# The first third of a feed-forward layer, walked as cells of weight block and column block

## The diff under test

The first third of the first feed-forward layer is no longer walked weight block by weight block. A list of 15 cells, each a weight block with a column block, gives the order: (0,0), (0,1), (1,0), (1,1), (0,2), (1,2), (2,0), (2,1), (2,2), then column block 3 with weight blocks 0, 1 and 2, and column block 4 likewise. The squares of a column block stand ahead of a whole cell in ScalarE's program, and its sum stands behind that cell in TensorE's, no longer between units. The cells (0,0) and (0,1) run with the feature chunk k as the outer loop over four PSUM banks; the other cells keep the old unit order. Weight blocks 0 and 1 arrive in two halves by k (rows of the reduction), where before block 0 came in two halves by column and block 1 whole. The queues alternate: each first half of a weight block waits for an early quarter of x, the quarters of x wait for halves of weights, column block 3 of x waits for weight block 2. Three small constants move from ScalarE's queue to the end of SyncE's loads, and the gains get a semaphore of their own.

```diff
@@ -80,26 +80,42 @@
             yield ("fold", nxt, s)
+CELLS = [(0, 0), (0, 1), (1, 0), (1, 1), (0, 2), (1, 2), (2, 0), (2, 1), (2, 2)] + [(b, s) for s in (3, 4) for b in range(3)]
+SUMS = {(0, 0): 1, (1, 0): 2, (1, 2): 3, (2, 1): 4}
+def first_steps():
+    yield ("sq", "f1", 0)
+    yield ("nrm", "f1", 0)
+    for cell in CELLS:
+        if cell in SUMS:
+            yield ("sq", "f1", SUMS[cell])
+        if cell == (2, 3):
+            yield ("kvsq",)
+        if cell == (0, 4):
+            yield ("kvn",)
+        yield ("cell",) + cell
+        if cell in SUMS:
+            yield ("nrm", "f1", SUMS[cell])
+        yield ("gate",) + cell
 def ffn_steps(f):
     order = ORDER_A if f == 1 else ORDER_B
     nxt = "mi" if f == 1 else "fin"
     for ti, (j0, kh) in enumerate(THIRDS):
-        for bi in range(kh // 2):
-            for i, s in enumerate(order):
-                if f == 1 and (ti, bi) == (0, 0):
-                    if i == 0:
-                        yield ("sq", "f1", 0)
-                        yield ("nrm", "f1", 0)
-                for u in range(4):
-                    if f == 1 and (ti, bi) == (0, 0) and i < 4 and u == (0 if i else 2):
-                        yield ("sq", "f1", i + 1)
-                        yield ("nrm", "f1", i + 1)
-                    yield ("in", ti, bi, s, u)
-                if f == 2 and (ti, bi, i) == (0, 0, 0):
-                    yield ("nrm", "f2", 0)
-            if f == 1 and (ti, bi) == (0, 1):
-                yield ("kvn",)
+        if f == 1 and ti == 0:
+            for step in first_steps():
+                yield step
+        else:
+            for bi in range(kh // 2):
+                for i, s in enumerate(order):
+                    for u in range(4):
+                        yield ("in", ti, bi, s, u)
+                    if f == 2 and (ti, bi, i) == (0, 0, 0):
+                        yield ("nrm", "f2", 0)
         if ti < 2:
             for s in order:
                 for o in range(8):
...
@@ -412,7 +429,8 @@
             return ps[banks.next(pe, 8, freed_by, key)]
         def ones_sum(key, n):
-            b = take(("nrm",) + key, act_ln)
+            b = ps[banks.take(pe, 0, act_ln, ("nrm",) + key)] if key == ("f1", 1) else take(("nrm",) + key, act_ln)
             pe.wait_ge(const_made, "ones")
             for k in range(8):
                 if k % 2 == 0:
...
@@ -437,10 +455,9 @@
             b = take(key, freed_by)
             n = NS[s]
-            if blk == 0 and col < 256:
-                pe.wait_ge(w0_in, "half")
-            else:
-                pe.wait_ge(w_in[blk % 4], blk)
+            if blk < 2:
+                pe.wait_ge(wh_in[blk], "half")
+            pe.wait_ge(w_in[blk % 4], blk)
             for k in range(n_k):
                 if normed and k % 2 == 0:
                     pe.wait_ge(h_made, normed + (k // 2,))
...
@@ -453,6 +470,28 @@
             kh = THIRDS[ti][1]
             pe.wait_ge(dve_out, ("u", f, ti, kh - 1, s))
             unit(("fo", f, ti, s, o), dve_out, B_OUT[f, ti, o // 4], (o % 4) * 128, U, s, n_k=kh)
+        def wide_cell(s):
+            keys = [("gu"[u % 2], 1, 0, u // 2, s) for u in range(4)]
+            bs = [take(key, dve_out if u % 2 else act_out) for u, key in enumerate(keys)]
+            n = NS[s]
+            for k in range(8):
+                if k == 0:
+                    pe.wait_ge(wh_in[0], "half")
+                elif k == 4:
+                    pe.wait_ge(w_in[0], 0)
+                if k % 2 == 0:
+                    pe.wait_ge(h_made, ("f1", s, k // 2))
+                for u in range(4):
+                    ins = t.matmul(bs[u][:, 0:n], lhsT=wsl[0][:, k * 512 + u * 128:k * 512 + (u + 1) * 128],
+                                   rhs=hT[:, k, C0[s]:C0[s] + n], start=(k == 0), stop=(k == 7))
+                    if k == 7:
+                        ins.then_inc(*group.mark(keys[u]))
+        def cell(bi, s):
+            for u in range(4):
+                unit(("gu"[u % 2], 1, 0, bi * 2 + u // 2, s), dve_out if u % 2 else act_out, B_IN[1, 0, bi], u * 128, hT, s, ("f1", s))
         def memory_keys():
             for c in range(8):
...
@@ -482,6 +521,11 @@
             for step in ffn_steps(f):
                 if step[0] == "nrm":
                     norm_sum(*step[1:])
+                elif step[0] == "cell":
+                    if step[1] == 0 and step[2] < 2:
+                        wide_cell(step[2])
+                    else:
+                        cell(*step[1:])
                 elif step[0] == "kvn":
                     ones_sum(("kv",), 256)
                 elif step[0] == "xk":
...
@@ -647,14 +691,22 @@
             act.wait_ge(act_ln, nk)
             a.activation(out=r[:, 0:n], in_=r[:, 0:n], func=AF.Exp, scale=-0.5).then_inc(*rstd_made.mark(key))
+        def gate(f, ti, jl, s):
+            key = ("g", f, ti, jl, s)
+            n = NS[s]
+            i = sgs.next(act, 2, dve_out, ("u", f, ti, jl, s))
+            act.wait_ge(group, key)
+            a.activation(out=sg[i][:, 0:n], in_=bank(key)[:, 0:n], func=AF.Silu).then_inc(*act_out.mark(key))
         def ffn(f):
             for step in ffn_steps(f):
                 if step[0] == "sq":
                     square_sub(*step[1:])
                 elif step[0] == "nrm":
                     root(step[1:], NS[step[2]])
+                elif step[0] == "kvsq":
+                    squares(("kv",), memT, 256, lambda o: (mem_in, "mem"))
                 elif step[0] == "kvn":
-                    squares(("kv",), memT, 256, lambda o: (mem_in, "mem"))
                     root(("kv",), 256)
                 elif step[0] == "xk":
                     for c in range(8):
...
@@ -666,16 +718,11 @@
                             copy_out(Vst[:, mc * 1024 + cb * 512:mc * 1024 + (cb + 1) * 512], bank(("v", mc, cb))[:, :], ("v", mc, cb))
                 elif step[0] == "in":
                     _, ti, bi, s, u = step
-                    first = f == 1 and (ti, bi) == (0, 0)
-                    if u % 2 or (first and u == 0):
-                        continue
-                    for jl in ((0, 1) if first else (bi * 2 + u // 2,)):
-                        key = ("g", f, ti, jl, s)
-                        n = NS[s]
-                        i = sgs.next(act, 2, dve_out, ("u", f, ti, jl, s))
-                        act.wait_ge(group, key)
-                        a.activation(out=sg[i][:, 0:n], in_=bank(key)[:, 0:n], func=AF.Silu).then_inc(*act_out.mark(key))
+                    if u % 2 == 0:
+                        gate(f, ti, bi * 2 + u // 2, s)
+                elif step[0] == "gate":
+                    for u in range(2):
+                        gate(1, 0, step[1] * 2 + u, step[2])
         def conv_gate(s, j):
             n = NS[s]
...
@@ -784,9 +831,7 @@
                     act.wait_ge(group, ("ss", i))
                     a.activation(out=ETs[i % 2], in_=bank(("ss", i))[:, 0:64], func=AF.Exp, scale=1.0 / 16.0).then_inc(*act_out.mark(("ss", i)))
-        for o_, i_ in ((gains[:], gains_d.rearrange("p (g k) -> p g k", g=6)), (psc[:], psc_d[:, :]), (cw[:], cw_d[:, :]),
-                       (invc[:], c_invc[:, :])):
-            a.dma_start(out=o_, in_=i_).then_inc(*init_in.mark("init"))
+        a.dma_start(out=gains[:], in_=gains_d.rearrange("p (g k) -> p g k", g=6)).then_inc(*gains_in.mark("gains"))
         ffn(1)
         act.wait_ge(kv_st, "kv")
...
@@ -858,6 +903,20 @@
             dve.wait_ge(h_made, (stage, s, 3))
             v.tensor_tensor(out=xs[s][:, o, :], in0=bank(key)[:, 0:n], in1=xs[s][:, o, :],
                             op=ALU.add).then_inc(*dve_out.mark(key))
+        def gated(f, ti, jl, s):
+            key = ("u", f, ti, jl, s)
+            c0, n = C0[s], NS[s]
+            dve.wait_ge(group, key)
+            dve.wait_ge(act_out, ("g", f, ti, jl, s))
+            if ti:
+                dve.wait_ge(group, ("fo", f, ti - 1, s, 7))
+            elif f == 2:
+                dve.wait_ge(group, ("sc", s, 3, 1))
+                if s == 0:
+                    dve.wait_ge(group, ("ss", 15))
+            v.tensor_tensor(out=U[:, jl, c0:c0 + n], in0=bank(key)[:, 0:n], in1=sg[sgs.index.get(key, 0)][:, 0:n],
+                            op=ALU.mult).then_inc(*dve_out.mark(key))
         def ffn(f):
             for step in ffn_steps(f):
...
@@ -1101,14 +1150,14 @@
             g.dma_start(out=Vb[i % 2], in_=cv_d[i * 128:(i + 1) * 128, :]).then_inc(*v_in[i % 2].mark(i))
-        half = [ap.rearrange("p (k c) -> p k c", k=8) for ap in (wsl[0][:, :], wts_d[0:128, :])]
-        g.dma_start(out=half[0][:, :, 0:256], in_=half[1][:, :, 0:256]).then_inc(*w0_in.mark("half"))
-        pool.wait_ge(x_in[0, 1], (0, 1))
-        g.dma_start(out=half[0][:, :, 256:512], in_=half[1][:, :, 256:512]).then_inc(*w_in[0].mark(0))
-        sent[0] = 1
-        pool.wait_ge(x_in[3, 1], (3, 1))
-        fetch(1)
-        pool.wait_ge(x_in[4, 3], (4, 3))
+        for b in range(2):
```

(33 more changed lines are left out.)

## The program it belongs to

```python
def _rms(x, g):
    xf = x.astype(jnp.float32)
    y = xf * lax.rsqrt(jnp.mean(xf * xf, axis=-1, keepdims=True) + EPS)
    return (y * g.astype(jnp.float32)).astype(x.dtype)

def _swiglu_half(x, g, w_in, w_out):
    h = _rms(x, g)
    gate, up = jnp.split(h @ w_in, 2, axis=-1)
    return x + 0.5 * ((jax.nn.silu(gate) * up) @ w_out)

def _layer(x, pos0, pool_hist, conv_hist, mem_k, mem_v, lw):
    ...
    x = _swiglu_half(x, g_ffn1, w_ffn1_in, w_ffn1_out)      # D_MODEL 1024, D_FF 2816
    z = _rms(x, g_mix) @ w_mix_in
    ...                                                     # windowed means, causal convolution
    x = x + jnp.concatenate([p, cb * yc], axis=-1) @ w_mix_out
    x = _cross_attn(x, g_xq, w_xq, w_xo, mem_k, mem_v)      # 4 heads, 256 memory tokens
    x = _swiglu_half(x, g_ffn2, w_ffn2_in, w_ffn2_out)
    return x, new_pool, new_conv
```

## Where the time went without the edit

| what | value |
|---|---|
| time, median of 3 runs | 1404.14 us (1403.99 to 1405.45) |
| profiled execution, its own time | 1405.19 us |
| profiled execution, span of the slowest core (core 7) | 1403.7 us (all cores: 1398.0 to 1403.7) |
| TensorE busy | 1361.1 us, 97% of the span |
| VectorE, ScalarE, GpSimd busy | 597.5, 375.9, 44.4 us |
| unit matmuls on hT (ps from hT and a weight slot) | 4800, mean 348 ns, idle before them 4.8 us |
| matmuls of the sums (ps from sq and ones) | 56, mean 375 ns, idle before them 19.5 us |
| TensorE busy, first of 40 slices | 4 tenths; 9 tenths in all but the last of the others |
| DMA | 89.75 MB, 64 GB/s over the span; 9 tenths and 8 tenths busy in the first two slices |

### One profiled run, no edit

One profiled execution on the slowest core, in us unless ns is written; L12 is line 12 of the kernel. 1 busy time (PEld: TensorE's weight loads), 2 busy tenths in 40 slices (PEclk: granted clock), 3 DMA queues, 4 the chain that ended last, 5 costly groups with the idle time before them and its releaser, 6 DMA issues.

```text
span 1403.7 us, 21378 instructions; the slowest of 8 cores (1398.0 to 1403.7 us)
## 1 busy us (share of the span) xinstructions
PE 1361.1 (97%) x7834; PEld 725.6 (52%) x7834; DVE 597.5 (43%) x1078; ACT 375.9 (27%) x719; POOL 44.4 (3%) x86
## 2 busy tenths in 40 slices
PE   4999999999999999999999999999999999999996
PEld 1455555555555555555555555555555555555553
DVE  2523522234222278876772257722432224322276
ACT  4631021100111134444334555411011110011132
POOL 0000000000000000000001111000000000000000
PEclk9999999999999999999999999999999999999998
DMA  9822172210811303003715788311131120311023
GB/s 230 172 43 41 18 134 45 47 31 1 150 31 34 57 17 61 17 1 60 123 31 93 128 148 139 58 24 30 31 61 30 31 55 6 61 30 31 1 104 152
DMA packets 21716, 89.75 MB, mean 64 GB/s; under 512 B 3824, under 2 KB 7024, under 8 KB 15728
## 3 DMA queue, kind: packets, MB, share of 16 engines
q0 software_dynamic: 13600, 66.20, 28.2%
q1 hardware_dynamic: 7440, 22.12, 4.6%
q10 hardware_dynamic: 576, 0.07, 0.0%
HBM read 142.97 MB, written 11.60 MB: 110 GB/s over the span
## 4 chain that ended last, share of the span: by engine, by line
PE 86%; DMA 5%; DVE 4%; ACT 2%; issue 2%; DVEq 0%; SPq 0%; POOL 0%; ACTq 0%; POOLq 0%
PE ps L447 82%; DMA Z<-cv 2%; DMA wsl<-wts 2%; DVE hT L819 1%; DVE xT L819 1%; ACT sq L631 1%; DVE xT L851 1%; DMA xT<-x 1%; PE ps L551 1%; PE ps L540 1%; PE ps L427 0%; PE ps L476 0%; PE ps L582 0%; PE ps L532 0%; ACT rstd L648 0%
## 5 line engine op out<-in xcount | busy, mean ns | idle before, releaser
L447 PE MATMUL ps<-hT,wsl 128*128 128x440 bf16 (+1 forms) x4800 | 896.5, 348 | 4.8 <-DVE hT L819 4.3
L447 PEld LDWEIGHTS ps<-hT,wsl 128*128 128x128 bf16 x4800 | 468.7, 98 | 419.2 <-issue 12.2
L447 PE MATMUL ps<-U,wsl 128*128 128x440 bf16 (+1 forms) x2080 | 387.3, 348 | 0.0
L902 DVE TENSOR_TENSOR U<-ps,sg 128x440 bf16<-128x440 f32 (+1 forms) x220 | 133.9, 611 | 477.2 <-PE ps L447 476.6
L447 PEld LDWEIGHTS ps<-U,wsl 128*128 128x128 bf16 x2080 | 204.0, 98 | 180.0 <-issue 2.0
L678 ACT ACTIVATE sg<-ps 128x440 f32<-128x440 f32 (+1 forms) x220 | 117.2, 534 | 599.3 <-PE ps L447 595.7
L851 DVE SCALAR_TENSOR_TENSOR xT<-ps,xT 128x440 f32<-128x440 f32 (+1 forms) x240 | 143.8, 610 | 130.4 <-PE ps L447 129.3
L819 DVE SCALAR_TENSOR_TENSOR hT<-xT,gains_sb,rstd 128x440 bf16<-128x440 f32 (+1 forms) x160 | 95.2, 666 | 59.8 <-ACT rstd L648 59.8
L631 ACT ACTIVATE sq<-xT 128x880 bf16<-128x880 f32 (+1 forms) x100 | 89.3, 922 | 106.1 <-DVE xT L851 59.1
L1090 POOL DMA_DIRECT2D wsl<-wts x47 | 24.9, 530 | 1083.6 <-PE ps L447 903.0
L859 DVE TENSOR_TENSOR xT<-ps,xT 128x440 f32<-128x440 f32 (+1 forms) x80 | 46.0, 605 | 14.5 <-PE ps L447 14.1
(11 more groups left out here) (68 smaller groups left out, 346.5 us busy)
## 6 DMA issues: line engine op xcount, KB each, us to landing
wsl<-wts POOLq DMA_DIRECT2D x43, 1024.0 KB, 10.0
Z<-ck POOLq DMA_DIRECT2D x16, 512.0 KB, 7.1
Z<-cv POOLq DMA_DIRECT2D x16, 512.0 KB, 9.7
xT<-x SPq DMA_DIRECT2D x16, 440.0 KB, 12.0
y<-xT SPq DMA_DIRECT2D x8, 880.0 KB, 3.6
wsl<-wts POOLq DMA_DIRECT2D x4, 768.0 KB, 9.7
xT<-x SPq DMA_DIRECT2D x4, 416.0 KB, 6.8
y<-xT SPq DMA_DIRECT2D x4, 416.0 KB, 2.5
```

The lines of the kernel that those rows point to most:

```text
L447: ins = t.matmul(b[:, 0:n], lhsT=wsl[blk % 4][:, k * 512 + col:k * 512 + col + 128], rhs=rhs[:, k, C0[s]:C0[s] + n], start=(k == 0), stop= ...
L902: v.tensor_tensor(out=U[:, jl, c0:c0 + n], in0=bank(key)[:, 0:n], in1=sg[sgs.index.get(key, 0)][:, 0:n], op=ALU.mult).then_inc(*dve_out.ma ...
```

## Expected

The start bounds the kernel, felt only through the first third's end: from 31 us, fourteen cells and the sums end about 119 us, 10 us earlier, some 9.5 with low clock; 1394.5 us forecast, range 1389.5 to 1400.

## Measured

Change in run time: +0.19%.

The changed kernel takes 1407.78 us at the median, beside 1404.55 us of the kernel before in the same comparison: a ratio of 1.0019 (95% interval 1.0010 to 1.0027). The changed kernel is slower by about 0.2%, where 0.7% faster was forecast. The profiled execution has a span of 1406.2 us on its slowest core, core 5; the others lie between 1397.5 and 1405.4 us. Profiles of before are of core 7.

A forecast was written before the change was run, and what follows sets the result against it.

The forecast's parts named there:

- The start and the pace: First third on TensorE: second cell starts near 31 us, and a cell of 32 matmuls takes 5.9 us at full pace.
- Its sum: End of first third: fourteen cells of 5.9 us, three sums of 1.5 us, 1 us for the memory's; about 119 us.
- the 1 us that it allowed for the low clock: First cells of the first third: a lower clock takes 1 us back, leaving a gain of some 9.5 us.
- The step that failed: First third after the second cell's start near 31 us: cells and sums add up to the end without waits, 10 us earlier.
- The other side: Transfers at the start: halves waiting for one another land block 1 12 us later; 1405 us; within 0.2% had 0.05.

## Afterwards

### Why the prediction was wrong

**The main cause.** The changed kernel makes VectorE work off the hT of the next column block, 4.8 us, before it takes a finished cell out of PSUM, three times in the first third. TensorE runs out of PSUM banks each time and waits 2.1 us, and behind 17 of these 24 waits (three on each of eight cores) it runs on at the low clock for a while. That eats what the earlier start brings. With the gates and the gated products put ahead of the next block's norm, and nothing else changed, the kernel takes 1396.71 us instead of 1407.78 us, 0.9942 of the kernel before. With that exchange on VectorE alone it takes 1401.59 us, on ScalarE alone 1408.02 us.

**The start and the pace were forecast rightly.** The prediction had the second cell begin near 31 us; it began at 29.61 us on the slowest core. It took 5.9 us for a cell, and with the gates first on both engines four cells ran in 23.95 us, 6.0 us each. Its sum put the third's last gated product at 119 us, or 120 us with the 1 us that it allowed for the low clock. In the kernel with the gates first that product starts at 120.71 us, and the kernel's time of 1396.71 us lies 2.2 us from the 1394.5 us forecast. That closeness is in part luck: the second cell began 1.0 us earlier than forecast (29.97 us), the low clock cost it 1.7 us and not 1 (7.79 us in place of 6.11), and a wait of 0.6 us for hT was not in the sum. The sum itself was off as well: 10 us less 1 us is a gain of 9 us, not 9.5.

**The step that failed** is the one that let fourteen cells, three sums of squares and the memory's sum follow each other from 31 us on with nothing between. The prediction said that the squares now run ahead of a whole cell, and has no word on what stands between a cell and the engines that read it out of PSUM; the wait for them was put at nothing without a reason. In the diff the new list yields the norm of the next block between a cell and its gates, and with it VectorE's eight instructions of hT. Before, sums stood between units, and the trace of that kernel shows no wait of TensorE for a gated product on any core.

**What the missed term measured.** On the slowest core of the changed kernel the three waits for gated products are 6.3 us, and 0.4 us for a gate comes with them. Behind the waits the same matmuls take 1.7 us longer when the clock has fallen: 13.74 us in place of 12.05 for 64, 7.79 in place of 6.11 for 32, 19.68 in place of 18.00 for 96. Cores on which it had not fallen show the shorter times, core 3 at the first wait, core 1 at the others:

```profile
51.05 12.05 PE L464 MATMUL ps<-hT,wsl 128*128 128x440 bf16 x64 [2.09 <-DVE U L918]
```

```profile
73.42 6.11 PE L464 MATMUL ps<-hT,wsl 128*128 128x440 bf16 x32 [2.07 <-DVE U L918]
...
89.33 18.00 PE L464 MATMUL ps<-hT,wsl 128*128 128x440 bf16 x96 [2.10 <-DVE U L918]
```

Three times 1.7 is 5.0 us, so 11.7 us in all. With the gates first the first product for x came 133.46 - 121.77 = 11.7 us earlier on that core, although that kernel has a wait of 0.6 us for hT and began its second cell 0.4 us later; so the changed kernel lost 1.0 us more than these parts. Two things make it up. Its fourth and ninth cells took 6.36 and 6.38 us, where they took 6.11 us with the exchange on ScalarE alone, together 0.5 us: their last unit needs the bank of a gate that ScalarE has not read yet. And a break in TensorE's stream costs some 0.17 us beside the wait, by an estimate from 6.11, 12.05 and 18.00 us for 32, 64 and 96 matmuls (32 more in one stream cost 5.94); four breaks against one are another 0.5 us.

**The low clock is a share of its own.** Cores 1 and 5 of the changed kernel have the same waits and not the same clock. Three stretches of 8 us around or just behind the ends of the three waits (start:end, length, busy time and count of TensorE and its weight loads, of VectorE, ScalarE and GpSimd, then granted clock, DMA share, GB/s), first core 1, then core 5:

```profile
52.00:60.00 8.00, 8.00 (x38) 3.97 (x37) 1.31 (x3) 4.14 (x6) 0.00 (x0) 0.85 0.99 273
74.00:82.00 8.00, 8.00 (x45) 4.22 (x44) 1.12 (x2) 4.67 (x6) 0.00 (x0) 1.00 0.00 0
92.00:100.00 8.00, 8.00 (x45) 4.22 (x44) 1.85 (x3) 1.08 (x3) 0.00 (x0) 1.00 0.00 0
```

```profile
52.00:60.00 8.00, 7.20 (x30) 3.45 (x31) 2.81 (x6) 2.37 (x5) 1.05 (x2) 0.79 1.01 295
74.00:82.00 8.00, 5.93 (x23) 2.68 (x23) 3.73 (x7) 4.33 (x6) 0.00 (x0) 0.79 0.00 0
92.00:100.00 8.00, 6.17 (x25) 2.94 (x26) 3.85 (x7) 1.60 (x3) 0.00 (x0) 0.79 0.00 0
```

Core 1 pays at one wait, core 5 at all three, and so do three others of the eight. The first product for x comes at 127.28 us on core 1 and at 133.46 us on core 5. Of these 6.2 us, 3.4 are the two stretches more behind the waits; 1.7 are the same at the second cell (7.79 us against 6.11) and 1.1 its later start. The spans, 1397.5 and 1406.2 us, differ by 2.5 us more, which arise behind the first third. The time of the kernel is that of the slowest core, so a loss that strikes each core by chance counts nearly in full. The prediction had allowed 1 us for the low clock, in the first cells only. Single microseconds of core 5, with the same columns, show what lies in such a mean:

```profile
52.00:53.00 1.00, 0.20 (x2) 0.14 (x3) 1.00 (x3) 0.30 (x1) 0.00 (x0) 1.00 0.98 264
53.00:54.00 1.00, 1.00 (x6) 0.52 (x5) 0.30 (x2) 0.74 (x2) 0.00 (x0) 0.79 0.93 268
54.00:55.00 1.00, 1.00 (x5) 0.35 (x4) 0.89 (x2) 0.00 (x0) 0.00 (x0) 0.50 0.95 271
...
56.00:57.00 1.00, 1.00 (x4) 0.45 (x3) 0.00 (x0) 0.00 (x0) 0.79 (x2) 0.50 1.12 271
57.00:58.00 1.00, 1.00 (x7) 0.49 (x5) 0.20 (x1) 0.00 (x0) 0.26 (x1) 1.00 0.97 307
```

The granted clock is 1.00 while TensorE waits (until 52.80 us), falls to 0.50 after it has gone back to work, and is 1.00 again from 57 us on. The Trainium skill (TensorE: Matmul & The Clock Gate, "What's actually happening") names two states, 1.2 and 2.4 GHz; the rows of 0.50 and 1.00 agree, and the row of 0.79 is the mean of the microsecond in which the clock fell. That the waits bring the low clock is borne out by their removal: on core 5 the granted clock from 50 to 110 us is 0.91 with them and 1.00 with the gates first, in this order:

```profile
50.00:110.00 60.00, 53.28 (x259) 26.30 (x257) 21.82 (x38) 24.85 (x37) 1.05 (x2) 0.91 0.27 69
```

```profile
50.00:110.00 60.00, 59.38 (x326) 31.53 (x325) 26.85 (x49) 28.83 (x42) 1.58 (x3) 1.00 0.29 77
```

Why a wait of the same length was followed by it on some cores and not on others stays open.

**The other side was a different one.** The prediction named halves of weight blocks and quarters of x that wait for one another as the strongest way to no gain, with x and weights 12 us late. Nothing of the kind is in the trace: the second cell began 7 us earlier than the second block before, the third cell, the first to need weight block 1, began at 37.24 us without a wait, and the kernel with the gates first, which has the same transfers, is the fastest of all that were measured.

### What to carry to other kernels

When a list of steps drives several engines at once, follow each step down every engine, to the one that empties PSUM: what a list puts between a matmul group and its reader keeps the banks taken, and TensorE stops one round of banks later. Ask of each moved step which engine's order it changes besides the one that it was moved for. Where a change removes waits, price the waits that the new order can make, with the low clock behind them, on the slowest core.

### What the runs showed of the hardware

TensorE's waits of 2.07 to 2.10 us in the changed kernel were followed by the low clock in some cases and not in others: of 24 (three waits on eight cores) 17 show the long duration behind them (5, 7 and 5 of eight). Each of the 17 costs nearly as much again as the wait, 1.7 us beside 2.1. In the rows of core 5 the clock fell not in the wait but about 1 us behind it, with TensorE at work again.

A change of ScalarE's function table (ACT_TABLE_LOAD, between a root and the gates behind it) showed as 1.28 us with the next activation 0.02 us behind it (47.11 + 1.28 = 48.39, the gates at 48.41). The Trainium skill (ScalarE: Activation LUTs, "What ACT_TABLE_LOAD costs") gives about 1,283 ns for the load, which agrees, and a drain of about 1,380 ns beside it, of which this stretch shows nothing: the root's last activation ends at 47.09 us and the load starts at 47.11 us.
